# A hybrid encoder layer on one Trainium2 core: the gates' projection of the last 384 tokens moved into attention's steps

## The chip, the cores and the metric

The kernel runs on one core of a Trainium2 chip. The metric is the time of one execution in microseconds of device time; lower is better. The engines are called by the profile's names: PE (TensorE), PEld (its weight loads), DVE (VectorE), ACT (ScalarE), POOL (GpSimd), SP (SyncE, whose queue issues most of the transfers here).

## The reference

One layer: a norm, one projection of 1152 tokens (1024 of a prompt, 8 streams of 16 new ones) into q, k, v of an attention, into the inputs of a gated delta rule, and into two gates of 1024 channels each; then both token mixers, the merge, an output projection and an MLP. Cut to what matters here:

```
h = _rms_norm(x, norm_mix_pre)
p = h @ w_in
qa, ka, va, qkv_b, z_b, a_b, b_b, gate_a, gate_b = jnp.split(p, split_at, axis=-1)
# prompt: 64-frame chunks, each reads itself and the 8 chunks before it
sc = jnp.einsum('blhd,bmhd->bhlm', qc, kb) * scale + bias
p = jax.nn.softmax(sc, axis=-1)
return jnp.einsum('bhlm,bmhd->blhd', p, vb)
# streams: 16 new frames read a cache of 512 keys and values and themselves
k_all = jnp.concatenate([cache_k, ka], axis=1)
...
merged = jax.nn.sigmoid(gate_a) * y_a + jax.nn.sigmoid(gate_b) * y_b
```

The gates are needed only at the merge, long after attention.

## The kernel before, in words

The stages follow each other with a barrier between: norm and first slabs, input projection, attention, delta rule, tail (merge, output projection, MLP). Each engine runs a list of its own, in order; semaphores are the only ties between the lists.

**Input projection** (`stage_in_proj`). The output columns are taken in 44 slabs of 128 channels; the last 16 of them are the gates. A product in split precision takes three matmuls: a slab of weights is loaded by SP (`load_slab`, 512 KB), copied to a rounded high part by ACT (`split_hi`, line 101), and the low part is the difference, made by POOL (`split_lo`, line 106). PE then runs, for each of three groups of 384 tokens, 8 chunks of the contraction times three matmuls (`slab_products`, line 116: 24 matmuls of 128x384 to a group). DVE copies the PSUM bank out (line 482), ACT stores the slab to `proj` in HBM. Raw, high and low part have two buffers each.

**Attention** (`stage_attention`). First "PRE": PE transposes v, k and the bias into place, SP loads the relative bias and the first two streams' caches. Then one loop over `st`, the step, written once for each engine: 8 chunks of 128 queries, each of 9 units u: 8 heads and, as the ninth, one stream of 16 rows over its cache. Step `st` of PE does, in this order: the scores of heads st and st+1 where st is even in its chunk (`scores_pair`, line 980) or of the stream (lines 991, 994); the transposes of the probabilities of unit st-3 (`turn`, line 1006); the values of unit st-5 (`values_pair`, line 1033, for two heads at once; `values_stream`, line 1047); and a side job (line 1021: one of four transposes of a stream's cached keys in head positions 3 to 6 of the chunk; line 1016 in position 7). ACT in step st: copies the transposed probabilities of unit st-3 out of PSUM (lines 819 and 822), the exponentials of unit st (line 847), the copy of the side job (line 836). DVE: scores to SBUF with bias and maximum (`soft`, line 884), output copies (line 917), reciprocal and scaling of unit st-1 (lines 905, 908). A chunk's keys are min(b+1, 5) blocks of 128. POOL has only masks to make ahead of the loop, and two copies of the bias (lines 786, 790), for which it waits; it is then free. The transposes of the next unit wait until ACT has copied those of the unit before, since `TR` is there once:

```
pe.wait_ge(tr_read, tiles(u - 1) + 1)
pe.wait_ge(p_scaled, u + 1)
```

Of the kernel before, what the change touches and what calls it, by code (L numbers as in the profile page):

```python
# [45 lines left out]
WRING = 2  # L46
SLAB = 4 * DC * P
# [62 lines left out]
def slab_products(pe, w, s, x_hi, x_lo, out, chunks, tokens):  # L110

    n = 3 * len(chunks)
    k = 0
    for c in chunks:
        for a, b in ((w.lo, x_hi), (w.hi, x_lo), (w.hi, x_hi)):
            last = pe.matmul(out, a[s][:, c, :], b[:, c, tokens], start=k == 0, stop=k == n - 1)  # L116
            k += 1
    return last
# [7 lines left out]
def stage_norm_in(env):  # L126
# [8 lines left out]
    with ExitStack() as c:  # L135
# [22 lines left out]
        def out_of(x_part, g):  # L158
            return x_part[:, 4 * (g % 2):4 * (g % 2) + 4, (g // 2) * P:(g // 2 + 1) * P]
# [120 lines left out]
        def _(pe):  # L280
            pe.sem_inc(w.prod, env.credit)

            def products(sl, g, part):

                tokens = slice(g * TG, (g + 1) * TG)
# [4 lines left out]
                for cc in range(part * DC // 2, (part + 1) * DC // 2):  # L290
                    for a, b in ((w.lo, env.x_hi), (w.hi, env.x_lo), (w.hi, env.x_hi)):
                        last = pe.matmul(env.ps[NTG * sl + g][:, 0:TG], a[sl][:, cc, :], b[:, cc, tokens],
                                         start=cc == 0 and a is w.lo, stop=cc == DC - 1 and a is w.hi and b is env.x_hi)
# [28 lines left out]
def stage_in_proj(env):  # L322

    nc, I = env.nc, env.inp
    with ExitStack() as c:
# [32 lines left out]
        HALF = NS // 2  # L358
        CREDIT = env.credit

# [26 lines left out]
        def _(act):  # L387
# [14 lines left out]

            def plain(a, b):
# [24 lines left out]
            plain(NZ // 2 + 2, HALF - 1)  # L428
            for s in range(2):
                evacuated(HALF - 1, s)  # L430
                store(act, HALF - 1, s)
# [4 lines left out]
        def _(dve):  # L436
# [38 lines left out]
            def plain(a, b):  # L475
                with dve.Fori(a, b) as i:
                    for s in range(2):
                        dve.wait_ge(sent[s], 16 * i + 16)
                        for g in range(NTG):
# [3 lines left out]
                                            ps[3 * s + g][:, 0:TG]).then_inc(free, 1)  # L483

            plain(1, NA // 2)
# [54 lines left out]
            plain(NZ // 2 + 2, HALF)  # L540

        @block.tensor
        def _(pe):
            pe.wait_ge(ab_land, 16)
            for g in range(NTG):
                if g == 2:
                    pe.wait_ge(ab_read, 2)
                for k in range(2 * DC):
                    part = (env.x_lo, env.x_hi)[k // DC]
                    last = pe.matmul(rows[g][32 * (k % 4):32 * (k % 4) + 32, 0:TG], wab[:, k % DC, :],  # L550
                                     part[:, k % DC, g * TG:(g + 1) * TG].bitcast(F32), start=k < 4, stop=k >= 2 * DC - 4)
# [8 lines left out]
            with pe.Fori(1, HALF) as i:  # L560
                for s in range(2):
                    pe.wait_ge(w.lo_made, 2 * i + s + 1 + WRING)
                    for g in range(NTG):
                        m = 3 * (2 * i + s) + g
                        pe.wait_ge(free, m + 1)
                        last = slab_products(pe, w, s, env.x_hi, env.x_lo, ps[3 * s + g][:, 0:TG],
                                             range(DC), slice(g * TG, (g + 1) * TG))
                        last.then_inc(prod, 1)


def stage_attention(env):
# [11 lines left out]
    k_l0, v_l0, k_l1, v_l1 = sems(env, "a", "k_cache_landed0", "v_cache_landed0", "k_cache_landed1",  # L583
                                  "v_cache_landed1")
    k_landed, v_landed = (k_l0, k_l1), (v_l0, v_l1)
    rb_in, ext_out, hank_in, sb_in, picked = sems(env, "a", "rb_in", "ext_out", "hank_in", "sb_in", "picked")
    far_made, = sems(env, "a", "far_made")
# [6 lines left out]
    with ExitStack() as c:  # L594
# [20 lines left out]
        hank = kt[0][:, :, :].rearrange("p a b -> p (a b)").rearrange("p (h m) -> p h m", m=2 * P)  # L615
# [11 lines left out]
        S = [c.enter_context(nc.psum_tensor(f"a_S{i}", [P, 1024], F32)) for i in range(2)]  # L627
        TR = c.enter_context(nc.psum_tensor("a_TR", [P, 1024], F32))
        TK, O = (c.enter_context(nc.psum_tensor(f"a_{name}", [P, 512], F32)) for name in ("TK", "O"))
# [9 lines left out]
        banks = [S[0][:, 0:512], S[0][:, 512:1024], S[1][:, 0:512], S[1][:, 512:1024]]  # L639
# [13 lines left out]


# [30 lines left out]
        def _(sp):  # L685
# [4 lines left out]
            sp.dma_start(hank, overlap).then_inc(hank_in, 16)  # L690
            def load_k(b):
                if b >= 2:
                    sp.wait_ge(tk_made, side["K", 4 * (b - 2) + 3] + 1)
                sp.dma_start(kc[b % 2][:, :, :], I["cache_attn_k"][0, b].rearrange("(t p) h d -> p t (h d)", p=P)
                             ).then_inc(k_landed[b % 2], 16)

            def load_v(b):
                if b >= 2:
                    sp.wait_ge(av_made, group(stream(b - 2)) + 1)
                sp.dma_start(vc[b % 2][:, :, :], I["cache_attn_v"][0, b].rearrange("(t p) h d -> p t (h d)", p=P)  # L700
                             ).then_inc(v_landed[b % 2], 16)

            for b in range(2):
                load_k(b)
                load_v(b)
            sp.wait_ge(pre_d, (NPRE) // 2)
            sp.wait_ge(pre_a, (NPRE + 1) // 2)
            for h in range(AH):
# [5 lines left out]
            for name, src in (("k", k_out[:, half, :]), ("v", vt[:, NPT, :])):  # L714
# [5 lines left out]
                         tail_out[HIST:ROWS, :]).then_inc(saved, 16)  # L720
            for a, ts in ((0, TP), (P, 0)):
                sp.dma_start(env.c0[:, :, a:a + P], env.proj[3 * AW:3 * AW + CONV, ts:ts + P].rearrange(
                    "(c p) t -> p c t", p=P)).then_inc(env.c_in, 16)
            for b in range(2, NB):
                load_k(b)
                load_v(b)
            sp.wait_ge(saved, 16 * 6)
# [125 lines left out]
        def _(dve):  # L853
# [69 lines left out]
            for st in range(STEPS):  # L923
# [19 lines left out]
                if 0 <= u < NU:  # L943
                    recip(u)
# [1673 lines left out]
```

## Time and profile before

| | |
|---|---|
| median of 3 runs | 2033.51 us (2029.74 to 2036.84) |
| profiled execution, first to last instruction | 2028.7 us |
| granted PE clock, mean | 0.988 |
| PE busy | 1945.0 us (96%) |
| DVE, ACT, POOL busy | 746.8, 634.4, 590.6 us |
| input projection, main loop | 68 to 594 us |
| attention: PRE, then the loop of steps | 595 to 610 us, 610 to 784 us |
| delta rule, tail (merge, projections, MLP) | from 784 us, from about 1000 us |

The profile gives no other time of the profiled execution than its span; the median lies 4.8 us above it (what lies around the span, and the spread of the runs). A busy PE is not PE at its peak: a row of one matmul is the time from its start to its end, and the next one starts before that end. What a matmul costs in a stream is the distance of two starts.

### The profile page before, as it was taken

The numbers are of one execution on the slowest core, as the hardware profiler recorded it, in microseconds if no ns is written. First come the engines' busy times: TensorE is split into PE (matmuls) and PEld (weight loads), VectorE is DVE, ScalarE is ACT, GpSimd is POOL, SyncE is SP. The second block draws the span as 40 slices with busy tenths as digits, with TensorE's granted clock in tenths as the row PEclk, the third lists the DMA queues.
The fourth block names the chain that finished last, engine by engine and source line by source line (L and its number), as shares of the span: only waits on it lengthen the run. The fifth ranks groups of instructions, "written<-read, shape, count | busy, mean of one in ns | idle before, by whom it ended". The sixth has DMA issues, their size and how long they took to land. (4 is left out here: it accounts for less than half of the span.)

```text
span 2028.7 us, 34282 instructions
## 1 busy us (share of the span) xinstructions
PE 1945.0 (96%) x14050; PEld 1759.9 (87%) x14050; DVE 746.8 (37%) x1482; ACT 634.4 (31%) x1283; POOL 590.6 (29%) x456
## 2 busy tenths in 40 slices
PE   7999999999998888899799999999999999999998
PEld 7899999999994566678699879999999999999997
DVE  5211777111125664565553182222222222222225
ACT  5101222100016664344443245222222222222222
POOL 3111111111132002543354144333333333333333
PEclk9999999999998998999899999999999999999999
DMA  4322223522227213131253232111111111111114
GB/s 119 108 89 88 76 88 118 209 88 88 88 97 238 92 64 84 44 96 39 62 158 105 104 125 88 47 43 42 42 42 42 42 42 42 42 42 42 42 60 169
DMA packets 159273, 169.22 MB, mean 83 GB/s; under 512 B 14187, under 2 KB 130043, under 8 KB 159150
## 3 DMA queue, kind: packets, MB, share of 16 engines
q1 hardware_dynamic: 152814, 141.52, 22.7%
q10 hardware_dynamic: 6336, 25.96, 3.2%
q8 instruction: 89, 1.46, 0.3%
q14 instruction: 34, 0.28, 0.0%
HBM read 126.84 MB, written 40.55 MB: 83 GB/s over the span
## 5 line engine op out<-in xcount | busy, mean ns | idle before, releaser
L2369 DVE TENSOR_TENSOR t_acc<-t_acc,t_B 128x512 f32<-128x512 f32 x252 | 173.3, 688 | 538.6 <-PE t_B L2475 538.6
L116 PE MATMUL i_ps<-x_hi,i_w_lo 128*128 128x384 f32 x1008 | 337.5, 335 | 0.0
L116 PE MATMUL i_ps<-x_hi,i_w_hi 128*128 128x384 f32 x1008 | 337.2, 335 | 0.0
L116 PE MATMUL i_ps<-x_lo,i_w_hi 128*128 128x384 f32 x1008 | 337.2, 335 | 0.0
L2462 PE MATMUL t_B<-t_merged_hi,t_wm_lo 128*128 128x384 f32 x768 | 256.9, 335 | 1.0 <-POOL t_wm_lo L2052 1.0
L2462 PE MATMUL t_B<-t_merged_lo,t_wm_hi 128*128 128x384 f32 x768 | 256.6, 334 | 0.0
L2462 PE MATMUL t_B<-t_merged_hi,t_wm_hi 128*128 128x384 f32 x768 | 256.6, 334 | 0.0
L106 POOL TENSOR_TENSOR i_w_lo<-i_w_raw,i_w_hi 128x1024 fp32r<-128x1024 f32 x44 | 105.4, 2395 | 433.4 <-ACT i_w_hi L101 433.4
L2052 POOL TENSOR_TENSOR t_wm_lo<-t_raw,t_wm_hi 128x1024 fp32r<-128x1024 f32 x49 | 118.8, 2425 | 295.9 <-ACT t_wm_hi L2127 295.9
L116 PEld LDWEIGHTS i_ps<-x_lo,i_w_hi 128*128 128x128 f32 x1008 | 189.8, 188 | 0.0
L116 PEld LDWEIGHTS i_ps<-x_hi,i_w_lo 128*128 128x128 f32 x1008 | 189.7, 188 | 0.0
L116 PEld LDWEIGHTS i_ps<-x_hi,i_w_hi 128*128 128x128 f32 x1008 | 189.6, 188 | 0.0
L2086 POOL TENSOR_TENSOR t_f_lo<-t_f,t_f_hi 128x384 fp32r<-128x384 f32 x96 | 97.5, 1016 | 212.6 <-ACT t_f_hi L2230 212.6
L101 ACT ACTIVATE i_w_hi<-i_w_raw 128x1024 fp32r<-128x1024 f32 x44 | 46.7, 1061 | 349.5 <-PE i_ps L116 324.4
L2127 ACT ACTIVATE t_wm_hi<-t_raw 128x1024 fp32r<-128x1024 f32 x49 | 51.4, 1051 | 316.6 <-PE t_B L2475 314.6
L482 DVE COPY i_out<-i_ps 128x384 f32<-128x384 f32 x78 | 43.5, 558 | 278.6 <-PE i_ps L116 278.6
L2462 PEld LDWEIGHTS t_B<-t_merged_hi,t_wm_lo 128*128 128x128 f32 x768 | 144.2, 188 | 1.8 <-POOL t_wm_lo L2052 1.3
L2462 PEld LDWEIGHTS t_B<-t_merged_lo,t_wm_hi 128*128 128x128 f32 x768 | 144.2, 188 | 0.6
L2462 PEld LDWEIGHTS t_B<-t_merged_hi,t_wm_hi 128*128 128x128 f32 x768 | 144.2, 188 | 0.0
L2475 PE MATMUL t_B<-t_wm_hi,t_f_lo 128*128 128x512 f32 x306 | 121.2, 396 | 0.0
L2475 PE MATMUL t_B<-t_wm_hi,t_f_hi 128*128 128x512 f32 x306 | 120.1, 393 | 0.0
L2475 PE MATMUL t_B<-t_wm_lo,t_f_hi 128*128 128x512 f32 x306 | 120.0, 392 | 0.0
(344 smaller groups left out, 3465.9 us busy)
## 6 DMA issues: line engine op xcount, KB each, us to landing
proj<-i_out ACTq DMA_DIRECT2D x44, 576.0 KB, 2.8
i_w_raw<-in_w_in SPq DMA_DIRECT2D x44, 512.0 KB, 3.9
t_raw<-in_w_up SPq DMA_DIRECT2D x32, 512.0 KB, 4.2
t_raw<-in_w_down SPq DMA_DIRECT2D x32, 512.0 KB, 3.6
t_gates<-proj SPq DMA_DIRECT2D x48, 192.0 KB, 2.7
a_k_cache<-in_cache_attn_k SPq DMA_DIRECT2D x8, 1024.0 KB, 6.1
a_v_cache<-in_cache_attn_v SPq DMA_DIRECT2D x8, 1024.0 KB, 5.3
d_c<-proj SPq DMA_DIRECT2D x3, 1536.0 KB, 7.6
```

Source lines behind the costliest of these rows:

```text
L101: act.activation(w.hi[s][:, :, :], w.raw[s][:, :, :], ACT.Copy).then_inc(w.hi_made, 1)
L106: pool.tensor_tensor(w.lo[s][:, :, :], w.raw[s][:, :, :], w.hi[s][:, :, :].bitcast(F32), ALU.subtract).then_inc(w.lo_made, 1)
L116: last = pe.matmul(out, a[s][:, c, :], b[:, c, tokens], start=k == 0, stop=k == n - 1)
L482: dve.tensor_copy(st[s][:, g * TG:(g + 1) * TG], ps[3 * s + g][:, 0:TG]).then_inc(free, 1)
L2052: pool.tensor_tensor(flat(lo), flat(raw[n % 2]), flat(h).bitcast(F32), ALU.subtract).then_inc(lo_made, 1)
L2086: pool.tensor_tensor(f_lo[j % 2][a][:, group(g)], f[e % 2][:, :], f_hi[j % 2][a][:, group(g)].bitcast(F32), ALU.subtract).then_inc(f_lo_ma ...
L2127: act.activation(flat(made_in(key)[0]), flat(raw[n % 2]), ACT.Copy).then_inc(hi_made, 1)
L2369: dve.tensor_tensor(a, a, B[(ND * j + d) % 4][:, :], ALU.add).then_inc(added, 1)
L2462: last = pe.matmul(B[5 + e % 3][:, 0:TG], p_[:, cc, :], q_[:, cc, group(g)], start=n == 0, stop=n == 3 * DC - 1)
L2475: done = pe.matmul(B[(ND * min(i, NP_ - 2) + d) % 4][:, :], p_[:, tile(t)], q_[:, cols], start=first and n == 0, stop=last and n == 5)
```

## The change

For the gates' 16 slabs the input projection now computes only the first two token groups (768 tokens, `KEPT`). The third group's normed input (`x_hi[2]`, `x_lo[2]`) stays in SBUF through attention, and its 16 slabs of 24 matmuls are placed in attention's steps 4 to 67, four steps to a slab: in the first three steps of a slab 3, 3 and 2 chunks of three matmuls, the first chunk ahead of `turn`, the rest behind it; in the fourth step none. The weights are loaded a second time (SP, one raw buffer), split by ACT in two halves, in the steps three and four of the slab before (for slab 0 in steps 1 and 2), and by POOL behind that; high and low part have two buffers. DVE copies each finished slab out of the bank `GP`, SP stores it.

Room for that: the streams' cached keys and values and the transposed keys have one buffer each instead of two, so each next load waits for the last reader of the one before; the two score tensors of 1024 columns become one of 1536, in which the outer 128 columns of both heads lie in one bank (`scores_at`), with one more wait of PE on itself; the load of the delta rule's first inputs (`c0`) moves behind the last gate. The second high and low buffers and the output tiles lie where the outputs saved early in attention lie, so slab 1 waits for `saved`.

The diff, cut to its core:

```
+KEPT = T - TG
@@ stage_in_proj: ACT, DVE and PE take the gates' slabs with two groups
+            def store_gates(i, s):
+                act.dma_start(env.proj[bass.ds((2 * i + s) * P, P), 0:KEPT], st[s][:, 0:KEPT]).then_inc(sent[s], 16)
-            plain(NZ // 2 + 2, HALF)
+            plain(GATES_AT, HALF, NTG - 1)
+            slabs(1, GATES_AT, NTG)
+            slabs(GATES_AT, HALF, NTG - 1)
@@ stage_attention: tiles
-        kc = [sb(f"k_cache{i}", [P, 4, AW]) for i in range(2)]
-        vc = [sb(f"v_cache{i}", [P, 4, AW]) for i in range(2)]
-        kt = [sb(f"k_cache_t{i}", [P, 4, REACH]) for i in range(2)]
+        kc, vc = sb("k_cache", [P, 4, AW]), sb("v_cache", [P, 4, AW])
+        kt = sb("k_cache_t", [P, 4, REACH])
-        S = [c.enter_context(nc.psum_tensor(f"a_S{i}", [P, 1024], F32)) for i in range(2)]
+        SB = c.enter_context(nc.psum_tensor("a_S", [P, 1536], F32))
+        NGATE, GSTEPS, GSTART = NSLAB[1], 4, 4
+        def gate_part(st):
+            n = st - GSTART
+            return divmod(n, GSTEPS) if 0 <= n < NGATE * GSTEPS else (None, None)
@@ SP
+            def load_gate_w(n):
+                if n:
+                    sp.wait_ge(w_lo_made, n)
+                sp.dma_start(w_raw[:, :, :], w_in[:, :, COL_GATE + n * P:COL_GATE + (n + 1) * P]).then_inc(w_landed, 16)
+            def store_gate(n):
+                sp.wait_ge(g_free, n + 1)
+                row = (NSLAB[0] + n) * P
+                sp.dma_start(env.proj[row:row + P, KEPT:T], g_out[n % 2][:, :]).then_inc(g_sent[n % 2], 16)
+            load_gate_w(0)          (ahead of the loads of bias_s and the stores of "saved")
+            for st in range(STEPS):
+                n, part_ = gate_part(st)
+                if part_ == 0 and n + 1 < NGATE:
+                    load_gate_w(n + 1)
+                if part_ == 2 and n:
+                    store_gate(n - 1)
+                b, h = divmod(st, STEP)
+                if h == 7 and b + 1 < NB:
+                    load_k(b + 1)
+                if h == 5 and 0 < b < NB:
+                    load_v(b)
@@ POOL, behind the two copies of the bias
+            for n in range(NGATE):
+                pool.wait_ge(w_hi_made, 2 * n + 2)
+                pool.tensor_tensor(w_lo[n % 2][:, :, :], w_raw[:, :, :], w_hi[n % 2][:, :, :].bitcast(F32), ALU.subtract
+                                   ).then_inc(w_lo_made, 1)
@@ ACT
+            def gate_high(n, half):
+                act.wait_ge(w_landed, 16 * n + 16)
+                if n >= 2:
+                    act.wait_ge(g_prod, n - 1)
+                if n == 1:
+                    act.wait_ge(saved, 16 * 6)
+                cs = slice(4 * half, 4 * half + 4)
+                act.activation(w_hi[n % 2][:, cs, :], w_raw[:, cs, :], ACT.Copy).then_inc(w_hi_made, 1)
             for st in range(STEPS):          (at the step's end)
+                if st in (1, 2):
+                    gate_high(0, st - 1)
+                n, part_ = gate_part(st)
+                if part_ in (2, 3) and n + 1 < NGATE:
+                    gate_high(n + 1, part_ - 2)
@@ DVE, at the end of a slab's third step
+            def gate_out(n):
+                dve.wait_ge(g_prod, n + 1)
+                dve.tensor_copy(g_out[n % 2][:, :], GP[:, 0:TG]).then_inc(g_free, 1)
@@ PE
+            def gates(n, cc):
+                if cc == 0:
+                    pe.wait_ge(w_lo_made, n + 1)
+                    if n:
+                        pe.wait_ge(g_free, n)
+                h, lo, xh, xl = w_hi[n % 2], w_lo[n % 2], env.x_hi[NTG - 1], env.x_lo[NTG - 1]
+                for a, b in ((lo, xh), (h, xl), (h, xh)):
+                    last = pe.matmul(GP[:, 0:TG], a[:, cc, :], b[:, cc, :],
             for st in range(STEPS):
+                n, part_ = gate_part(st)
                 ... (scores)
+                if n is not None and part_ < 3:
+                    gates(n, 3 * part_)
                 if 0 <= st - 3 < NU:
                     turn(st - 3)
+                if n is not None:
+                    for cc in range(3 * part_ + 1, min(3 * part_ + 3, DC)):
+                        gates(n, cc)
```

How it moves instructions, at the places that the prediction speaks of. First PE, from step 47 (head position 2 of chunk 5) into step 48: `a_S` are scores, `a_TR` the transposes, `a_O` values, `a_TK` the cached keys. Before:

```order
L980 MATMUL a_S<-k,q 128x512 x2
L980 MATMUL a_S<-k,q 128x128 x2
L1006 MATMUL a_TR<-ident,a_s_1667 128x128 x5
L1006 MATMUL a_TR<-ident,a_s 128x128 x5
L1033 MATMUL a_O<-a_p_t_1668,a_v_tok 64x128
```

and with the change, where step 48 begins with the first matmul of a new slab (its low part is `a_gate_w_lo_1797`):

```order
L1078 MATMUL a_S<-k,q 128x128
L1078 MATMUL a_S<-k,q 128x512 x2
L1078 MATMUL a_S<-k,q 128x128
L1109 MATMUL a_TR<-ident,a_s_1788 128x128 x5
L1162 MATMUL a_GP<-x_hi,a_gate_w_lo_1797 128x384
L1162 MATMUL a_GP<-x_lo,a_gate_w_hi_1795 128x384
L1162 MATMUL a_GP<-x_hi,a_gate_w_hi_1795 128x384
L1109 MATMUL a_TR<-ident,a_s 128x128 x5
L1162 MATMUL a_GP<-x_hi,a_gate_w_lo_1797 128x384
```

Between the transposes of step 47 and the first use of the new slab PE has nothing else in its list there. ACT in steps 46 and 47 with the change (`a_p_t` the copies of the transposes, `a_s` the exponentials):

```order
L888 ACTIVATE a_p_t_1790<-a_TR 128x512
L891 ACTIVATE a_p_t_1790<-a_TR 128x128
L925 ACTIVATE a_s,a_rsum<-a_s,a_nmax 128x640
L900 ACTIVATE a_gate_w_hi_1795<-a_gate_w 128x512
L888 ACTIVATE a_p_t<-a_TR 128x512
L891 ACTIVATE a_p_t<-a_TR 128x128
L925 ACTIVATE a_s,a_rsum<-a_s,a_nmax 128x640
L900 ACTIVATE a_gate_w_hi_1795<-a_gate_w 128x512
```

The two rows of line 900 are new; the second is the last of step 47. POOL's list, of which the first row of line 858 is that of slab 0:

```order
L851 COPY a_bias<-a_bias 128x8x384
L852 MEMSET a_bias 64x8x64
L855 COPY a_bias_s<-a_bias_s 128x384
L858 TENSOR_TENSOR a_gate_w_lo_1796<-a_gate_w,a_gate_w_hi_1794 128x1024
L858 TENSOR_TENSOR a_gate_w_lo_1797<-a_gate_w,a_gate_w_hi_1795 128x1024
```

The rows up to line 855 stood there before; the split of slab 0 comes behind them, though PE wants it in step 4.

## Rows read from the trace of the kernel before

**Rows 1.** The page: span, and busy time of each engine.

```profile
span 2028.7 us, 34282 instructions
PE 1945.0 (96%) x14050; PEld 1759.9 (87%) x14050; DVE 746.8 (37%) x1482; ACT 634.4 (31%) x1283; POOL 590.6 (29%) x456
```

**Rows 2.** Stretches: length; PE, PEld, DVE, ACT, POOL busy; PE's clock, DMA share, GB/s.

```profile
68.00:594.00 526.00, 526.00 (x3030) 525.69 (x3026) 164.06 (x277) 79.50 (x74) 96.44 (x41) 1.00 0.30 99
611.00:621.00 10.00, 7.40 (x37) 4.84 (x38) 6.13 (x34) 6.70 (x25) 8.67 (x20) 0.66 0.90 327
```

**Rows 3.** PE alone in attention's steps 8 to 75, and its longest wait there.

```profile
621.00:780.00 159.00, 138.68 (x1433) 0.99 0.31 100
...
PE a_TR L1006 <- ACT a_p_t L819: 8.1, 14, 0.7
```

**Rows 4.** The projection's matmuls (ns), splits and load of a slab; attention's side copy.

```profile
L116 PE MATMUL i_ps<-x_hi,i_w_hi x1008: 334/334/522, 68.9 to 593.7; 128*128 128x384 f32 x168
L101 ACT ACTIVATE i_w_hi<-i_w_raw 128x1024 fp32r<-128x1024 f32 x44 | 46.7, 1061 | 349.5 <-PE i_ps L116 324.4
L106 POOL TENSOR_TENSOR i_w_lo<-i_w_raw,i_w_hi 128x1024 fp32r<-128x1024 f32 x44 | 105.4, 2395 | 433.4 <-ACT i_w_hi L101 433.4
i_w_raw<-in_w_in SPq DMA_DIRECT2D x44, 512.0 KB, 3.9
...
L836 ACT ACTIVATE a_k_cache_t<-a_TK 128x512 f32<-128x512 f32 x32 | 19.1, 598 | 17.4 <-PE a_TK L1021 17.1
```

**Rows 5.** Timeline, steps 47 to 49: start us, us, engine, line, count [idle before].

```profile
708.57 1.35 PE L980 MATMUL a_S<-k,q 64*128 64x512 f32 x8
709.85 0.77 PE L1006 MATMUL a_TR<-ident,a_s 128*128 128x128 f32 x5
710.54 0.60 ACT L819 ACTIVATE a_p_t<-a_TR 128x512 f32<-128x512 f32 x1 [1.53 <-PE a_TR L1006]
711.20 0.77 PE L1006 MATMUL a_TR<-ident,a_s 128*128 128x128 f32 x5 [0.58 <-ACT a_p_t L819]
711.20 0.83 ACT L847 ACTIVATE a_s<-a_s,a_nmax 128x640 f32<-128x640 f32 x1
711.89 1.31 PE L1033 MATMUL a_O<-a_p_t,a_v_tok 128*64 128x128 f32 x20
712.01 0.59 ACT L819 ACTIVATE a_p_t<-a_TR 128x512 f32<-128x512 f32 x1
713.13 0.65 PE L1021 MATMUL a_TK<-ident,a_k_cache 128*128 128x128 f32 x4
713.72 1.35 PE L980 MATMUL a_S<-k,q 64*128 64x512 f32 x8
```

**Rows 6.** Attention's first steps: POOL's copies of the bias, PE at step 8.

```profile
616.91 2.75 POOL L786 COPY a_bias<-a_bias 128x3072 f32<-128x3072 f32 x1
620.37 0.50 POOL L790 COPY a_bias_s<-a_bias_s 128x384 f32<-128x384 f32 x1
623.31 0.48 PE L1006 MATMUL a_TR<-ident,a_s 128*128 128x128 f32 x1
```

**Rows 7.** PE's clock: after a wait in the tail, and by attention's 1.2 us wait.

```profile
1177.50 1.97 PE L2417 MATMUL t_B<-ident,t_y 128*128 128x128 f32 x8 [2.21 <-DVE t_y L2322]
...
1176.00:1177.00 1.00, 0.00 (x0) 1.00 0.00 0
1179.00:1180.00 1.00, 1.00 (x5) 0.50 0.84 315
1180.00:1181.00 1.00, 1.00 (x4) 0.63 0.36 143
...
740.00:742.00 2.00, 0.91 (x34) 1.00 0.00 0
```

**Rows 8.** Timeline of the projection: a slab's split on POOL, DVE beside it.

```profile
308.17 2.39 POOL L106 TENSOR_TENSOR i_w_lo<-i_w_raw,i_w_hi 128x1024 fp32r<-128x1024 f32 x1 [10.09 <-ACT i_w_hi L101]
308.26 2.85 DVE L525 TENSOR_SCALAR i_y<-i_raw_prompt,convw 128x1024 f32<-128x1024 f32 x1
```

More of the change, by code:

```diff
@@ L107, in split_lo, with slab_products @@
                        ALU.subtract).then_inc(w.lo_made, 1)
-def slab_products(pe, w, s, x_hi, x_lo, out, chunks, tokens):
+def slab_products(pe, w, s, x_hi, x_lo, out, chunks):
     n = 3 * len(chunks)
@@ L115, in slab_products @@
         for a, b in ((w.lo, x_hi), (w.hi, x_lo), (w.hi, x_hi)):
-            last = pe.matmul(out, a[s][:, c, :], b[:, c, tokens], start=k == 0, stop=k == n - 1)
+            last = pe.matmul(out, a[s][:, c, :], b[:, c, :], start=k == 0, stop=k == n - 1)
             k += 1
@@ L290, in products @@
                 for cc in range(part * DC // 2, (part + 1) * DC // 2):
-                    for a, b in ((w.lo, env.x_hi), (w.hi, env.x_lo), (w.hi, env.x_hi)):
-                        last = pe.matmul(env.ps[NTG * sl + g][:, 0:TG], a[sl][:, cc, :], b[:, cc, tokens],
-                                         start=cc == 0 and a is w.lo, stop=cc == DC - 1 and a is w.hi and b is env.x_hi)
+                    for a, b in ((w.lo, env.x_hi[g]), (w.hi, env.x_lo[g]), (w.hi, env.x_hi[g])):
+                        last = pe.matmul(env.ps[NTG * sl + g][:, 0:TG], a[sl][:, cc, :], b[:, cc, :],
+                                         start=cc == 0 and a is w.lo, stop=cc == DC - 1 and a is w.hi and b is env.x_hi[g])
                 if part == 1:
@@ L358, in stage_in_proj, with counts @@
         HALF = NS // 2
+        GATES_AT = NSLAB[0] // 2
         CREDIT = env.credit
+        def counts(g, groups):
+            return NTG - g if g == groups - 1 else 1
         @block.sync
@@ L427, in _ @@
                     store(act, i, s)
-            plain(NZ // 2 + 2, HALF - 1)
+            with act.Fori(GATES_AT, HALF - 1) as i:
+                for s in range(2):
+                    split_hi(act, w, i + 1, s)
+                    evacuated(i, s)
+                    store_gates(i, s)
             for s in range(2):
                 evacuated(HALF - 1, s)
-                store(act, HALF - 1, s)
+                store_gates(HALF - 1, s)
             act.wait_ge(env.v_in, 16)
@@ L478, in plain @@
                         dve.wait_ge(sent[s], 16 * i + 16)
-                        for g in range(NTG):
+                        for g in range(groups):
                             m = 3 * (2 * i + s) + g
@@ L559, in _, with slabs @@
             last.then_inc(ab_made, 1)
[L560 to L568, printed above, removed]
+            def slabs(a, b, groups):
+                with pe.Fori(a, b) as i:
+                    for s in range(2):
+                        pe.wait_ge(w.lo_made, 2 * i + s + 1 + WRING)
+                        for g in range(groups):
+                            m = 3 * (2 * i + s) + g
+                            pe.wait_ge(free, m + 1)
+                            last = slab_products(pe, w, s, env.x_hi[g], env.x_lo[g], ps[3 * s + g][:, 0:TG], range(DC))
+                            last.then_inc(prod, counts(g, groups))
+            slabs(1, GATES_AT, NTG)
+            slabs(GATES_AT, HALF, NTG - 1)
 def stage_attention(env):
@@ L652, in keys_of, with scores_at, stream_scores @@
             return b, h, n, (b - n + 1) * P
+        def scores_at(u, a, z):
+            first = 0 if u % 2 == 0 else 1536 - (keys_of(u)[2] * P if prompt(u) else KEYS)
+            return SB[:, first + a:first + z]
+        def stream_scores(u):
+            return (SB[:, 0:REACH], SB[:, REACH:KEYS]) if u % 2 == 0 else (SB[:, 1024:1536], SB[:, 1024 - P:1024])
         def turned_p(u):
@@ L1049, in values_stream @@
                 last.then_inc(av_made, 1)
+            def gates(n, cc):
[6 more added lines that the diff above has]
+                    last = pe.matmul(GP[:, 0:TG], a[:, cc, :], b[:, cc, :],
+                                     start=cc == 0 and a is lo, stop=cc == DC - 1 and a is h and b is xh)
+                if cc == DC - 1:
+                    last.then_inc(g_prod, 1)
             for st in range(STEPS):
+                n, part_ = gate_part(st)
                 if st < NU:
```

131 lines of the change are left out of this document (79 added, 52 removed).

## The prediction

> **What bounds the kernel now.** I read the page first, then busy time by stretches, the waits, the timeline of one pair of steps, and the granted clock around two waits. PE is busy for 96% of the span [rows 1]. In the projection it is busy in every one of 526 us [rows 2]: work removed there is time removed. In attention's steps it is not: 138.7 of 159 us, so 20.3 us are idle, the largest wait being that of the transposes for ACT's copy, 8.1 us in 14 recorded waits [rows 3]. That is what matmuls moved there can fill. In the steps PE and ACT go hand in hand: from the scores at 708.57 PE runs on until it waits 0.58 us for ACT's copy at 711.20, and ACT works off copy, exponential, copy behind PE's transposes [rows 5]. Neither can run a step ahead of the other, and the rest of the argument hangs on that.
>
> **Removed: 16 slabs x 24 matmuls.** 1008 x 3 of them start between 68.1 and 593.7 us [rows 2, 4]: 525.9 / 3024 = 0.174 us each, although a row of one shows 0.334. 384 x 0.174 = **66.8 us less**, if PE stays the bound. A gates' slab there now lasts 48 x 0.174 = 8.3 us; behind the end of a slab the next but one needs 1.06 us of ACT and 2.4 of POOL, and its load 3.9 [rows 4]. It fits, so the whole of it counts.
>
> **Added on PE.** The same 384 matmuls, 24 x 0.174 = 4.17 us to a slab, 66.8 in all. They fill PE's idle time: at most 20.3 us (I take it all, since nearly every wait lies behind a transpose next to which a chunk now stands). Had the waits stayed away, the change would so gain about 20.
>
> **The wait that comes with it.** PE's first matmul of slab n+1 is the first thing in its list in step 4n+8 but for scores, and it needs the low part. POOL makes that only after the second half of the high part, the last instruction of ACT's step 4n+7, behind that step's copy and exponential; and the copy waits for PE's transposes in step 4n+7. I follow it in steps 47 and 48, where the order shows nothing between transposes and slab on PE. From the start of the transposes (709.85 in [rows 5]): transposes 0.69 (the distance 711.20 to 711.89), ACT's copies to 711.20, 0.66, exponential to the next copy at 712.01, 0.81, half a slab rounded 0.53 (half of 1.06), POOL 2.39 [rows 4]: 5.1 us. PE is through after 0.69, so it stands **4.4 us**. The other positions leave PE something to do in between: scores 1.28, values 1.24, cached keys 0.59 [rows 5]; but a side copy on ACT costs 0.6 [rows 4], and ACT is up to 0.9 late by the first half a step earlier. Worked out in the same way for four slabs in a row (those that begin in steps 40, 44, 48, 52), from the end of the transposes on:
>
> - step 40: chain 6.0, PE's work 3.1 (values, keys, scores): wait 2.9
> - step 44: chain 5.4, work 1.5 (the streams' turn and scores): 3.9
> - step 48: chain 4.4, work 0: 4.4
> - step 52: chain 5.4, work 1.8 (values, keys): 3.6
>
> Mean 3.7; in the early chunks the exponentials are shorter, so 3.6. Queued behind it on PE are the step's transposes, for which ACT and DVE wait, and through them everything; nothing hides it. Slabs 2 to 15: 14 x 3.6 = **50 us**.
>
> **The start.** Slab 0 is wanted in step 4, but its split stands in POOL's list behind the copies of the bias, whose last ends at 620.87 [rows 6]; plus 2.39, the low part is there at 623.3. At that time PE of before has come to the transposes of step 8, 623.31 [rows 6]. The change has then before it slab 0 (4.2), what PE did in steps 4 to 8 (an estimate from 7.4 us busy in 611 to 621 at clock 0.66, [rows 2]: 4.5 at full clock) and slab 1's wait (4.4): **13.1 us** later in step 8. The wait of slab 1 for the saved outputs ends inside that.
>
> **The clock.** PE stood 2.21 us in the tail before 1177.50, and its granted clock was 1.00 before, 0.50 (1.2 GHz) in 1179 to 1180, and 1.00 again from about 1180.4 [rows 7]: 2.9 us of work at half speed, 1.45 us lost. After a wait of 1.2 us in attention it stayed 1.00 in 740 to 742 [rows 7]. Attention's new waits are 2.9 to 4.4 us, above the one that lost the clock. I price each at that one loss, 14 x 1.45 = **20 us**; the bounds are 0 and twice that, the clock of attention's first steps having stayed low for longer (0.66 on average over 10 us, [rows 2]). The Trainium skill (TensorE: Matmul & The Clock Gate, section on HAM oscillation) has a kernel whose wait in every turn of a loop halves the clock every time; by it all 14 waits pay, by the 1.2 us row none would. The trace speaks for the skill from 2.2 us on.
>
> **At nothing.** ACT's 32 halves and DVE's 16 copies are on the way only as far as counted above: they are busy for 6.7 and 6.1 of 10 us in the first steps [rows 2]. The single cached buffers: keys are loaded in position 7 and wanted in position 3, five steps of over 2.3 us later, values later still, against an estimated 8 us for 1 MB, twice the 3.9 of a slab of 512 KB [rows 4]; if that cover went, a late load would stop PE in the side job. The far scores' wait on PE itself has two matmuls of 512 columns in front of it. Changing between kinds of matmul: scores, transposes and values follow without a gap [rows 5], so 0; the upper bound is a drained pipe (0.334 - 0.174 = 0.16) for some 80 pieces, 13 us. The delta rule's first load has twelve steps left to land in.
>
> **Sum**, against the profiled span: -66.8 + 13.1 (steps to 8) + 15 x 4.17 = 62.6 + 50 - 20.3 = +38.6; with the clock +59. The median of the runs stands 4.8 above the span, so 2033.5 + 59 = **2092 us**.
>
> **Rivals.**
> 1. The waits come but the clock holds, or PE loses little in it: +38.6, 2072. For it: attention's present waits never cost the clock after step 8. Against: rows 7.
> 2. Faster. The split is ready in time, because PE, held by ACT now and then, is the later of the two and ACT does its halves in idle time. Then -66.8 + 13.1 + 62.6 - 20.3 = -11.4: 2022. It decides at a mean wait of 11.4 / 14 = 0.8 us a slab. For it: ACT is busy for 6.7 of 10 us [rows 2], and POOL has nothing else to do there. Against: ACT's list ties the half to the transposes of the very step before, and POOL's 2.4 us alone exceed what PE has left to do in most positions.
> 3. Worse: POOL's splits hold DVE. A scaling of one 128x1024 tile took DVE 2.85 us, ending 0.55 after POOL's split had ended that began just before it [rows 8]. Attention's scaling (line 908) is such an operation; where it falls into a split it comes up to 2.4 us late, and if PE's transposes wait for it in each slab, 15 x 2.4 = 36 more: 2128. Against: the transposes take it two steps later, and PE stands during the split anyway. By the Trainium skill (GPSIMD Engine Reference, section 1, Specifications) the interfaces to SBUF are shared by both engines; that agrees with rows 8 and would put this rival's delays into every slab.
> 4. That the work isn't moved as said: the order shows it moved, so no chance.
>
> **Numbers.** Forecast 0.58; rival 1 0.20; rival 2 0.10; rival 3 0.10; 0.02 for a balance of smaller waits that ends within 0.3% (6 us, what a measurement of this kernel tells from no change). Faster 0.10, same 0.03, slower 0.87. The range holds the forecast with the clock's upper bound and some of the 13 us for switches, and rival 1 with shorter waits: 2052 to 2122.
>
> **What would show it.** Projection: PE busy throughout, ended 67 us earlier, near 527. Attention's steps: from about 543 to 843, 300 us where they took 174 (280 without loss of the clock); PE idle before the low part's matmul for POOL, 15 or 16 times, of 2.9 to 4.4 us (one of over 8 at step 4), some 55 to 60 in all; the wait for ACT's copy gone from three steps in four; clock at 0.50 for some us behind most waits. If PE's waits for POOL sum to under 12 us, the theory is wrong and the kernel faster.

## The result and the profile after

The changed kernel takes 2095.7 us (median of 4 runs, 2095.2 to 2099.2) against 2033.2 for the kernel before on the same chip (2029.7 to 2036.8): a ratio of 1.0311, 95% interval 1.0296 to 1.0326. It is slower by 62 us, where +59 was forecast. From here on, line numbers are those of the changed kernel: the gates' matmuls in attention are L1162, ACT's halves L900, POOL's subtraction L858, the transposes L1109.

The page first (it answers to [rows 1]), span and engines: PE is as many instructions, in a longer span.

```profile
span 2093.5 us, 34428 instructions
...
PE 1963.9 (94%) x14050; PEld 1780.3 (85%) x14050; DVE 755.9 (36%) x1482; ACT 653.9 (31%) x1315; POOL 628.4 (30%) x472
...
L1162 PE MATMUL a_GP<-x_hi,a_gate_w_lo 128*128 128x384 f32 x128 | 59.3, 463 | 62.7 <-POOL a_gate_w_lo L858 62.7
```

Then the stretches (columns as in [rows 2]): the shortened projection, and attention's steps.

```profile
68.00:527.00 459.00, 459.00 (x2641) 459.00 (x2640) 155.13 (x261) 79.50 (x74) 96.12 (x41) 1.00 0.32 107
...
543.00:840.00 297.00, 228.85 (x1812) 180.78 (x1814) 117.10 (x369) 128.92 (x326) 47.82 (x40) 0.89 0.34 103
```

The projection is still packed to its last microsecond, and ends 67 us earlier: the first scores start at 542.9 us, where they started at 610.4. Attention's steps now leave PE idle for 68.2 of 297 us, and the mean granted clock in them is 0.89 [rows 3: 0.99]. From the first scores to the last turned tile of the streams they took 173.4 us (610.4 to 783.9), and now 305.4 (542.9 to 848.3): 132.0 more, against 67.5 less in the projection, so +64.5 of the span's growth of 64.8. (The medians grew by 62.5; the profiled execution before was one of the quicker ones.)

The waits of PE in attention (us in all, times, longest; [rows 3] had ACT's copy at the top with 8.1):

```profile
PE a_GP L1162 <- POOL a_gate_w_lo L858: 62.7, 16, 9.8
PE a_O L1150 <- ACT a_p_t L891: 1.2, 1, 1.2
PE a_O L1150 <- ACT a_p_t L888: 1.1, 1, 1.1
...
PE a_S L1094 <- ACT a_k_cache_t L914: 0.6, 1, 0.6
PE a_TR L1109 <- ACT a_p_t L888: 0.6, 1, 0.6
```

One wait has taken the place of most others, once in each of 16 slabs: between the first scores and the last turned tile PE was idle for 23.9 us before and is for 69.7 now, of which only 7.0 are not waits for POOL. In the timeline the first matmul of a slab carries it. These are slabs 0, 1, and 8 to 13:

```profile
556.55 0.69 PE L1162 MATMUL a_GP<-x_hi,a_gate_w_lo 128*128 128x384 f32 x1 [9.76 <-POOL a_gate_w_lo L858]
569.87 0.69 PE L1162 MATMUL a_GP<-x_hi,a_gate_w_lo 128*128 128x384 f32 x1 [2.67 <-POOL a_gate_w_lo L858]
...
684.82 0.45 PE L1162 MATMUL a_GP<-x_hi,a_gate_w_lo 128*128 128x384 f32 x1 [2.23 <-POOL a_gate_w_lo L858]
701.23 0.44 PE L1162 MATMUL a_GP<-x_hi,a_gate_w_lo 128*128 128x384 f32 x1 [2.72 <-POOL a_gate_w_lo L858]
719.18 0.44 PE L1162 MATMUL a_GP<-x_hi,a_gate_w_lo 128*128 128x384 f32 x1 [4.07 <-POOL a_gate_w_lo L858]
737.52 0.69 PE L1162 MATMUL a_GP<-x_hi,a_gate_w_lo 128*128 128x384 f32 x1 [4.70 <-POOL a_gate_w_lo L858]
757.99 0.69 PE L1162 MATMUL a_GP<-x_hi,a_gate_w_lo 128*128 128x384 f32 x1 [3.62 <-POOL a_gate_w_lo L858]
775.69 0.44 PE L1162 MATMUL a_GP<-x_hi,a_gate_w_lo 128*128 128x384 f32 x1 [2.60 <-POOL a_gate_w_lo L858]
```

Slabs 8 to 13 are the ones that begin in steps 36 to 56. A duration of 0.69 in place of 0.44 shows that the clock had already fallen when the matmul began; in the 0.44 rows it fell a moment later or not at all. How one such wait comes about stands in the timeline of steps 42 to 44 (rows of DVE and weight loads left out):

```profile
711.12 0.83 ACT L925 ACTIVATE a_s<-a_s,a_nmax 128x640 f32<-128x640 f32 x1
...
712.72 0.71 PE L1109 MATMUL a_TR<-ident,a_s 128*128 128x128 f32 x5
...
713.41 0.62 ACT L900 ACTIVATE a_gate_w_hi<-a_gate_w 128x512 fp32r<-128x512 f32 x1
...
713.93 0.59 ACT L888 ACTIVATE a_p_t<-a_TR 128x512 f32<-128x512 f32 x1
...
714.57 0.84 ACT L925 ACTIVATE a_s<-a_s,a_nmax 128x640 f32<-128x640 f32 x1
714.71 0.40 PE L1097 MATMUL a_S<-k,a_q_diag 128*32 128x128 f32 x8
...
715.85 0.63 ACT L900 ACTIVATE a_gate_w_hi<-a_gate_w 128x512 fp32r<-128x512 f32 x1
...
716.55 2.58 POOL L858 TENSOR_TENSOR a_gate_w_lo<-a_gate_w,a_gate_w_hi 128x1024 fp32r<-128x1024 f32 x1 [15.38 <-ACT a_gate_w_hi L900]
...
719.18 0.44 PE L1162 MATMUL a_GP<-x_hi,a_gate_w_lo 128*128 128x384 f32 x1 [4.07 <-POOL a_gate_w_lo L858]
```

From the transposes of step 43 (712.72) ACT goes through half, copy, exponential and second half (with a side copy of 0.60 ahead of them and two small output copies ahead of the second half) to 716.48, then POOL subtracts until 719.13. PE ended its last scores at 715.11 and stands for 4.07 us. POOL itself had been idle for 15.38 us: it is not the slow engine, it is handed its work last.

The start, in the timeline (it answers to [rows 6]): POOL's copies of the bias, slab 0's subtraction behind them, the transposes of step 8.

```profile
550.30 2.75 POOL L851 COPY a_bias<-a_bias 128x3072 f32<-128x3072 f32 x1
...
553.69 0.50 POOL L855 COPY a_bias_s<-a_bias_s 128x384 f32<-128x384 f32 x1
554.16 2.34 POOL L858 TENSOR_TENSOR a_gate_w_lo<-a_gate_w,a_gate_w_hi 128x1024 fp32r<-128x1024 f32 x1
...
570.99 0.41 PE L1109 MATMUL a_TR<-ident,a_s 128*128 128x128 f32 x1
```

And the clock, in short stretches of PE (length, PE busy, clock, DMA share, GB/s) around the waits that end at 684.82, 701.23 and 757.99:

```profile
684.00:686.00 2.00, 1.18 (x8) 0.97 0.10 6
686.00:688.00 2.00, 2.00 (x8) 0.50 0.93 232
701.00:705.00 4.00, 3.77 (x56) 1.00 0.50 133
...
757.00:758.00 1.00, 0.01 (x1) 0.78 0.00 0
758.00:761.00 3.00, 3.00 (x11) 0.51 0.65 172
761.00:762.00 1.00, 1.00 (x10) 1.00 1.09 306
```

Read in the same way in stretches of half a microsecond from 543 to 850, the clock is low for 68.5 us, in 53.3 of which PE is busy; I take it that this work would have lasted half as long at 2.4 GHz, so 26.7 us are lost. The kernel before had 8.9 such busy microseconds, 4.5 lost. The difference is 22 us. It is an estimate from above: the gates' matmuls start 0.32 us apart at the low clock (583.27, 583.59, 583.91) and 0.17 to 0.18 at the high one (761.08, 761.25, 761.43), a little less than a factor of two, which would give 20.

In the runs that follow, the busy time at low clock is read in the same way between the first scores and the last turned tile of each run, so that nothing of the delta rule behind it is counted.

### The profile page after: what moved, and what is told of

The parts are those of the page before. It is cut to its first block and busy times, and to the rows that moved or that the text cites. A ratio compares the mean times of both kernels' runs of the same rounds, so it can differ in the third digit from the quotient of the medians.

```text
span 2093.5 us, 34428 instructions
## 1 busy us (share of the span) xinstructions
PE 1963.9 (94%) x14050; PEld 1780.3 (85%) x14050; DVE 755.9 (36%) x1482; ACT 653.9 (31%) x1315; POOL 628.4 (30%) x472
## 3 DMA queue, kind: packets, MB, share of 16 engines
q1 hardware_dynamic: 171758, 153.06, 23.9%
q8 instruction: 93, 1.52, 0.3%
## 5 line engine op out<-in xcount | busy, mean ns | idle before, releaser
L117 PE MATMUL i_ps<-x_hi,i_w_lo 128*128 128x384 f32 x880 | 294.8, 335 | 0.0
L117 PE MATMUL i_ps<-x_lo,i_w_hi 128*128 128x384 f32 x880 | 294.6, 335 | 0.0
L117 PE MATMUL i_ps<-x_hi,i_w_hi 128*128 128x384 f32 x880 | 294.5, 335 | 0.0
L117 PEld LDWEIGHTS i_ps<-x_lo,i_w_hi 128*128 128x128 f32 x880 | 165.7, 188 | 0.0
L117 PEld LDWEIGHTS i_ps<-x_hi,i_w_hi 128*128 128x128 f32 x880 | 165.7, 188 | 0.0
L117 PEld LDWEIGHTS i_ps<-x_hi,i_w_lo 128*128 128x128 f32 x880 | 165.6, 188 | 0.0
L2249 ACT ACTIVATE t_wm_hi<-t_raw 128x1024 fp32r<-128x1024 f32 x49 | 51.4, 1052 | 316.1 <-PE t_B L2597 314.6
L1162 PE MATMUL a_GP<-x_hi,a_gate_w_lo 128*128 128x384 f32 x128 | 59.3, 463 | 62.7 <-POOL a_gate_w_lo L858 62.7
```

Of the source, the lines that this page charges most:

```text
L117: last = pe.matmul(out, a[s][:, c, :], b[:, c, :], start=k == 0, stop=k == n - 1)
L1162: last = pe.matmul(GP[:, 0:TG], a[:, cc, :], b[:, cc, :], start=cc == 0 and a is lo, stop=cc == DC - 1 and a is h and b is xh)
L2249: act.activation(flat(made_in(key)[0]), flat(raw[n % 2]), ACT.Copy).then_inc(hi_made, 1)
```

## The experiments

The theory: the late low part is the whole loss, 63 us of waits and 22 of clock behind them, against a gain of some 20 from the idle time that the moved matmuls fill; it is late because ACT's halves are the last thing in the two steps right before the slab. The rivals: the single buffers of the cache; the loads' place on SP's queue; the clock as something that goes with this stage whatever the waits; ACT's added work.

**The buffers alone.** The gates' third goes back to its own stage.

```diff
-        plain(GATES_AT, HALF, NTG - 1)
+        plain(GATES_AT, HALF, NTG)
```

(PE's loop over the slabs and ACT's stores likewise, and the gates' loads, halves, subtractions and matmuls are out of attention's steps.)

> The third of the gates' projection goes back to its own stage before attention; what stays of the change is the single buffers of the cache keys and values and the scores' shared bank. My theory puts the whole loss in the gates' slabs (waits 50 and the clock behind them) and nothing in the buffers: 2034 us, within 0.3% of the kernel before (2028 to 2040). The rival, that a part of the loss is the cache loads, now issued only when the one buffer is free, gives 8 waits of up to 3.6 us, so 2040 to 2063.

Measured: 2034.7 us, ratio to the kernel before 0.9999 (0.9983 to 1.0015). Buffers and shared bank cost nothing that can be measured, to about 3 us, so the loss of 62 belongs to the moved work. (The profiled execution was the slowest of the ten, 2040.6: its steps took 179.4 us, 6 more than before, with 20.1 us busy at low clock instead of 8.9. The waits hardly differ, PE is idle for 25.0 us there; why the clock was low for longer in this one execution, no run shows.)

**The gates' third left out.**

> This leaves out the computation of the gates' projection of the third group of tokens altogether: the projection is as short as in the changed kernel and attention carries no slab. What attention costs in the change beyond its old cost is then the changed kernel minus this one. If the projection's term is right (384 matmuls of 0.174 us), this is 66.8 below the kernel before: 1968 us (1962 to 1975). If the projection's end was covered by something else and less went away, it is nearer 1980.

Measured: 1968.5 us, ratio 0.9681 (0.9655 to 0.9708), 65.8 below the kernel before (the interval is 59 to 70). The removed term of 66.8 agrees. And with nothing to fill it, the old wait stands in PE's list as before:

```profile
PE a_TR L1098 <- ACT a_p_t L879: 8.1, 14, 0.7
```

**ACT's halves one step earlier.** Parts 1 and 2 of the slab before, in place of 2 and 3.

```diff
-                if part_ in (2, 3) and n + 1 < NGATE:
-                    gate_high(n + 1, part_ - 2)
+                if part_ in (1, 2) and n + 1 < NGATE:
+                    gate_high(n + 1, part_ - 1)
```

> Edit: ACT rounds the two halves of slab n+1 in steps two and three of slab n, not three and four; nothing else moves. Theory (PE's wait for POOL comes from the place of ACT's second half in its list): every low part is ready one step of 2.4 to 3 us earlier, so the 14 waits of slabs 2 to 15 fall from 50 us to about 11 in sum, the clock is kept in most slabs (23 us lost now), and the time falls from 2095.7 to about 2034 (2026 to 2046); the 9.8 us wait of slab 0 stays. Rival (the weight slab's transfer or POOL itself is late, and the place in ACT's list doesn't matter): the waits stay above 25 us in sum, ACT waits for the load in their place, 2065 or more.

Measured: 2038.1 us, ratio 1.0012 (1.0003 to 1.0022), 58 below the changed kernel. PE's waits for POOL:

```profile
PE a_GP L1162 <- POOL a_gate_w_lo L858: 23.9, 14, 9.0
```

From 62.7 to 23.9, and the busy time at low clock from 53.3 to 8.0: 38.8 + 22.7 = 61.5, where the steps became 59.7 shorter (305.4 to 245.7). The same instructions on the same engines, one step earlier: ACT's added work and the loads are not the cause.

**The first slab in step 8**, where step 4 was.

```diff
-        NGATE, GSTEPS, GSTART = NSLAB[1], 4, 4
+        NGATE, GSTEPS, GSTART = NSLAB[1], 4, 8
```

> Edit: the gates take steps 8 to 71 instead of 4 to 67. Theory (slab 0's split behind POOL's bias copies stops PE in step 4): the wait of 9.8 us at step 4 goes, since the low part is there by step 8; step 8 is reached 15 us earlier but slab 0 (4.2 us) and one full wait come later, so about 10 us less: 2086 (2082 to 2090); waits for POOL in slabs 1 to 15 stay at 50 to 56 us in sum. Rival (the start of attention is held by something else, the cached keys or the saved outputs): less than 3 us gained, 2093 or more.

Measured: 2097.6 us, ratio 1.0300 (1.0283 to 1.0318): no gain, a miss. The wait itself went as expected:

```profile
PE a_GP L1162 <- POOL a_gate_w_lo L858: 53.8, 15, 4.7
```

8.9 us less. But other waits grew (PE is idle for 5.2 us less in all: one wait for ACT's copy is now 2.5 us long), and the busy time at low clock grew from 53.3 to 71.7 us, which costs 9.2. One part of that lies at the start, where the clock is low for 13.7 us in either kernel. With the slab in step 4 PE spent most of that spell waiting (busy for 3.9 us), now it works in it (9.5). In the stretch around it, length, PE busy, clock, DMA share, GB/s, first the changed kernel, then this run:

```profile
545.00:560.00 15.00, 4.94 (x22) 0.54 0.75 250
...
545.00:560.00 15.00, 9.94 (x51) 0.57 0.79 263
```

That is 2.8 of the 9.2 us. The other 6.4 are in the later spells, which hold 12.8 us more of work although the waits for POOL there are about as long as before (52.9 and 53.8 us); no run here shows why the clock was low there more often. So the wait had stood in time that was worth less than its length, and the rest of the missing gain stays open.

**Both of these.**

> Edit: the two edits above together. Theory: their gains add, 2095.7 - 62 - 10 = 2024 (2014 to 2036), faster than the kernel before the change (2033.2), because now PE's idle time in attention is filled and little is given back. Rival (the idle time was never fillable, the gain of 20 us doesn't exist): no faster than 2033.

Measured: 2033.0 us, ratio 0.9991 (0.9980 to 1.0003), 5 us better than the earlier halves alone, 9 above the expectation. Of its waits for POOL these remained:

```profile
PE a_GP L1162 <- POOL a_gate_w_lo L858: 13.0, 12, 1.7
```

13.0 and 2.0 for the clock (12.9 us busy at low, less the 8.9 of the kernel before, halved) stand against 13.4 of other idle time that was filled (10.5 are left of 23.9): the move has just paid for itself. One step was not early enough. Here, behind the earlier halves, the first slab in step 8 did bring its 5 us.

**The clock kept in the wait.** 24 matmuls of 128 columns into an unused part of the gates' bank stand ahead of each wait from slab 1 on.

```diff
+                        for _ in range(24):
+                            pe.matmul(GP[:, TG:512], xh[:, 0, 0:P], xh[:, 0, 0:P], start=True, stop=True)
+                    pe.wait_ge(w_lo_made, n + 1)
```

> Edit: ahead of each wait for a slab's low part PE runs 24 matmuls of 128 columns (about 2 us) into columns 384 to 511 of the gates' bank, which nobody reads; no wait is removed. Theory (each wait of 2.2 to 4.7 us costs the clock, 23 us in all, on top of the wait itself): PE's idle time before POOL's part falls by the 2 us of each, the end of each wait stays where it is, the clock stays at 1.00 behind them, and the time falls by about 20: 2075 (2070 to 2082). Rival (the low clock costs nothing, because other engines set the pace there): 2093 to 2098.

Measured: 2085.1 us, ratio 1.0246 (1.0228 to 1.0263), 10.6 below the changed kernel where 20 were expected: outside the expected range of 2070 to 2082, but the rival (2093 or more) is out, though PE does 360 matmuls more. In 12 of the 16 slabs PE still stands until POOL is done; the busy time at low clock within attention fell from 53.3 to 23.6 us, worth 14.9, and attention's steps are 13.4 shorter (543.4 to the last scores at 825.8, where 542.9 to 838.7). So the clock's part of the loss is a real, separate price of the waits. It did not all come back, since waits of 1 to 2 us remained behind the added matmuls, and behind five of them, 1.02 to 2.08 us long, the clock still fell; two of the five:

```profile
642.11 0.69 PE L1165 MATMUL a_GP<-x_hi,a_gate_w_lo 128*128 128x384 f32 x1 [1.60 <-POOL a_gate_w_lo L858]
728.22 0.69 PE L1165 MATMUL a_GP<-x_hi,a_gate_w_lo 128*128 128x384 f32 x1 [2.08 <-POOL a_gate_w_lo L858]
```

**Slab 0 for all** (its loads, halves and subtractions after the first slab are gone as well).

```diff
-                    pe.wait_ge(w_lo_made, n + 1)
+                    pe.wait_ge(w_lo_made, 1)
-                h, lo, xh, xl = w_hi[n % 2], w_lo[n % 2], env.x_hi[NTG - 1], env.x_lo[NTG - 1]
+                h, lo, xh, xl = w_hi[0], w_lo[0], env.x_hi[NTG - 1], env.x_lo[NTG - 1]
```

> All 16 slabs multiply slab 0's two parts, so the same matmuls are issued, but the weights of 15 slabs are left out: no load, no halves on ACT, no subtraction on POOL and no wait for it after slab 0. The changed kernel without 53 us of waits and without the clock lost behind them, about 20: 2023 us (2016 to 2030). If the waits only stood in for other waits behind them (for the turned tiles' copies on ACT), it stays above 2035.

Measured: 2018.9 us, ratio 0.9930 (0.9902 to 0.9957), 77 below the changed kernel, and PE's only wait for POOL is slab 0's 9.3 us; 7.2 us are idle beside it. No other wait came up behind the removed ones.

**The load alone one step earlier.**

```diff
-                n, part_ = gate_part(st)
+                n, part_ = gate_part(st + 1)
                 if part_ == 0 and n + 1 < NGATE:
                     load_gate_w(n + 1)
+                n, part_ = gate_part(st)
```

> The changed kernel with each slab's load issued one step earlier and nothing else moved. The load lands in some 4 us there and ACT waits for one once, for 1.9 us; what is late is ACT's second half and POOL's subtraction behind it. So the waits for POOL stay at about 60 us and the time at 2096 us (2088 to 2100). The rival, that the loads' place on SP's queue is what makes the slabs late, gives 2035 to 2060.

Measured: 2096.2 us, ratio 1.0300 (1.0273 to 1.0326), waits for POOL 61.7 us in 16. ACT waits for a load once, for 1.6 us; the loads were not what made the slabs late.

**Halves two steps earlier, alone.** Parts 0 and 1; slab 0 still in step 4.

```diff
-                if part_ in (2, 3) and n + 1 < NGATE:
-                    gate_high(n + 1, part_ - 2)
+                if part_ in (0, 1) and n + 1 < NGATE:
+                    gate_high(n + 1, part_)
```

> The changed kernel with ACT's two halves of each slab two steps earlier (parts 0 and 1) and nothing else: the first slab still begins in step 4. The 15 later waits should go altogether, as they went from 13 us to none between the version with both edits and the best one (15 us there); only slab 0's wait of 9 us stays, behind POOL's copies of the bias. 2038 - 15 = 2023 us (2016 to 2030), 0.6% below the kernel before, and 5 above the same with the first slab in step 8 (2018). The rival, that slab 1's first half, now due in step 4, waits there for the stores of the outputs and holds ACT's copies, gives 2030 or more, with that wait in ACT's trace.

Measured: 2020.9 us, ratio 0.9937 (0.9915 to 0.9958).

```profile
PE a_GP L1162 <- POOL a_gate_w_lo L858: 10.8, 2, 9.9
```

Two lines, moved by two steps, are worth 75 us: the waits fell by 51.9 and the busy time at low clock by 49.5 (to 3.8), which is 24.8 more: 76.7 together, where the steps became 74.8 shorter. This and the run with slab 0 for all settle the theory: with the low part in time, a loss of 62 us turns into a gain of 14 or 15. The two lie 2 us apart, within their intervals, so the loads, halves and subtractions of 15 slabs cost nothing that can be measured once they are in time.

**All of it: halves two steps earlier, first slab in step 8, load one step earlier.**

> As in both early edits together (2033), and each slab's load issued one step earlier, its halves in parts 0 and 1: the 13 us of waits for POOL that were left in that trace (12, the longest 1.7 us) should go, and a little of the clock with them: 2019 us (2012 to 2027), 0.7% below the kernel before. The rival: the waits left are not what holds that version, but ACT's queue, on which each half stands ahead of the exponent and the turned copies; then it is 2030 to 2036 and PE's waits for ACT's copies grow by what POOL's shrink.

Measured: 2015.8 us (6 runs, 2012.1 to 2018.1), ratio 0.9908 (0.9887 to 0.9929): the fastest, 18.5 below the kernel before. In its timeline of one slab (its L901 is ACT's half, L859 the subtraction, L749 SP's issue of the load) the subtraction is done at 677.63, 1.1 us before PE's first matmul with it starts at 678.74, so there is little to spare:

```profile
669.66 0.63 ACT L901 ACTIVATE a_gate_w_hi<-a_gate_w 128x512 fp32r<-128x512 f32 x1
...
674.50 0.63 ACT L901 ACTIVATE a_gate_w_hi<-a_gate_w 128x512 fp32r<-128x512 f32 x1
...
675.21 2.42 POOL L859 TENSOR_TENSOR a_gate_w_lo<-a_gate_w,a_gate_w_hi 128x1024 fp32r<-128x1024 f32 x1 [11.74 <-ACT a_gate_w_hi L901]
...
677.65 0.37 SPq L749 DMA_DIRECT2D a_gate_w<-in_w_in  x1
```

In its stretch of attention's steps PE stands for only 8.3 of 217 us:

```profile
545.00:762.00 217.00, 208.66 (x1806) 162.18 (x1808) 116.43 (x368) 128.06 (x327) 47.66 (x40) 0.96 0.43 136
```

It lies 47.3 us above the run without the gates' third by the medians (51.4 by the steps of the two profiled executions, 225.5 and 174.1): of 66.8 us of matmuls 15 to 20 went into idle time.

**The same without the moved load.**

> The best version without its one moved load: first slab in step 8, halves in parts 0 and 1, the load still in part 0. ACT then reaches the first half about a step after the load was issued and stands waiting for the 4 us that it takes, with the exponents and the turned copies queued behind it: 1 to 2 us a slab on the path, 2016 + 15 to 30 = 2040 us (2025 to 2060), and ACT's wait for the load shows 15 times in its trace. The rival, that the load has slack there too, gives 2016, and then moving it did nothing.

Measured: 2017.9 us, ratio 0.9914 (0.9890 to 0.9938): the rival, not my theory. ACT does stand for the load (us in all, times, longest),

```profile
ACT a_gate_w_hi L900 <- DMA a_gate_w<-in_w_in: 12.6, 7, 3.3
```

but in 7 slabs, not 15, and in time that ACT had to spare: its waits for PE's transposes are 50.9 us here and 56.6 with the load moved. PE's list of waits hardly differs; it has one wait for POOL, of 0.9 us. The medians are 2 us apart, within the intervals; whether the moved load brings anything stays open. Against the run above with the halves two steps earlier and slab 0 still in step 4, the first slab in step 8 makes the steps 4.2 us shorter: 8.2 less idle, but 9.9 more busy at low clock, all of it in the spell at the start, which takes 5.0 back.

## Why the prediction came true, step by step

| term | predicted | measured |
|---|---|---|
| projection shorter | -66.8 | -67.5 (first scores); -65.8 (third left out) |
| step 8 later than before | +13.1 | +15.2 |
| waits of slabs 2 to 15 | 50 | 50.2 |
| their clock | 20 | 23 |
| idle time filled | -20.3 | -17.0 (idle beside the waits for POOL, 23.9 to 7.0); -19.7 as what is left of the balance |
| in all, against the run's median | +59 | +62.5 |

The balance of the steps: 66.8 of matmuls + 62.7 of waits + 22.2 of clock - 19.7 = 132.0. The last term is what is left, so the balance closes by construction. Read directly, 17.0 us of idle time were filled; of the 2.7 between, some 2 go if the low clock costs the factor of the matmuls' distances (0.32 to 0.175) in place of two.

- **The wait that comes with it** is the step on which the sign hung, and it held: a mean of 3.6 us, found from one pair of steps in the old timeline and POOL's 2.39. For the four slabs worked out one by one (steps 40, 44, 48, 52) 2.9, 3.9, 4.4 and 3.6 were forecast, and 2.72, 4.07, 4.70 and 3.62 came. All 14 lay between 2.23 and 4.71, wider than the forecast 2.9 to 4.4; the mean was right. The moved work itself held no surprise: the half took 0.62, a little more than half of 1.06 (0.53), and the subtraction 2.34 to 2.58.
- **The start** came out 2.1 us short. The term took slab 1's wait as 4.4 (it was 2.67) and the work around it at full clock, while the clock is low for 13.7 us from 545.9 on and again behind slab 1's wait: two errors that partly cancel. That a wait in slow time costs less than its length was seen only in the runs with the first slab in step 8.
- **The clock** was priced at one loss of 1.45 us for each of 14 waits. 12 of the 14 lost it; from 583 us on 46.1 busy microseconds ran at 0.50, 23 us in place of 20, so 1.9 for each that lost it: the number lost too high and the price too low, so that the 20 came out close partly by luck. By the Trainium skill (TensorE: Matmul & The Clock Gate, section on HAM oscillation) every turn of such a loop pays; the trace agrees for 12 of 14. The run with matmuls put into the wait shows that two thirds of this part (14.9 of 22.2 us) can be had back without an earlier end of the wait.
- **At nothing**: buffers and shared bank (in one run) and the loads' place on the queue (in another) cost nothing that can be measured; halves, subtractions and DVE's copies show no wait of PE once they are in time. The upper bound of 13 us for changes between kinds of matmul was not needed: with the clock taken at half, the moved matmuls added 64.1 us of busy time, under the 66.8 of their term. No run tests that cost by itself.
- **Rival 1** (the clock holds, 2072) fell: it held behind 2 waits of 14. **Rival 2** (the split is ready in time, 2022) describes no accident but the kernel with the halves two steps earlier, 2020.9; its price was right, its condition was not met by the change as it stands.
- **Rival 3** (POOL's splits hold DVE) was right in kind and wrong in place. DVE's scaling, L992, takes 0.55 us at the median; where it falls into a split it takes up to 2.6 [rows 8 showed such a pair], as in these rows of the timeline:

```profile
629.02 2.39 DVE L992 TENSOR_SCALAR a_s<-a_s,a_rinv 128x384 f32<-128x384 f32 x1
645.39 2.61 DVE L992 TENSOR_SCALAR a_s<-a_s,a_rinv 128x512 f32<-128x512 f32 x1
791.50 2.03 DVE L992 TENSOR_SCALAR a_s<-a_s,a_rinv 128x640 f32<-128x640 f32 x1
```

Seven of the 72 scalings were so stretched beyond 0.95 us, in 7 of the 16 splits and not in every slab, each while a split ran, and each ended within 0.4 us of the split's end. None reached PE, which stood for the same split anyway: its one wait for this line, 0.67 us at 545.30, was there before too. In the fastest version one still takes 2.56 us, beside POOL's copy of the bias, and PE's list has again the one wait of 0.7.

## What to carry to other kernels

When work is moved under another stage to fill its idle time, look first at the order in which its inputs are made: here the matmuls were free in part, and the last instruction of ACT's previous step, with POOL's 2.4 us behind it, cost 85 us in waits and clock, where the idle time gave 17 to 20. Count the producers' chain back from the step that needs it and place its first link a whole chain earlier, not one step; the memory for it was there. And price an idle time by the clock in which it stands: a wait in fast time costs its length and the slow work behind it, one in slow time costs less, since the work that takes its place runs slowly.

## What the runs showed of the hardware that was not expected

- The length of a wait does not alone decide whether the clock falls behind it. In the changed kernel it fell behind 2.23 us (684.82) and held behind 2.72 (701.23) and 2.60 (775.69); in the version with earlier halves it fell to 0.50 behind a wait of 1.89 us (604.87) and held behind 1.62, 1.58 and 1.52; with matmuls put into the wait it fell behind 1.60 (642.11), 1.27 (709.88) and 1.02 (597.09), and held behind 1.55 (582.07); in the kernel before it held behind four waits of 1.2. What the clock had been doing before, or what PE did around the wait, must count too; no run here takes that apart.
- A long wait at the start of attention (9.8 us) is worth less than its length, since it stands where the clock is low for some 14 us. With the first slab in step 8 the idle time fell each time and the busy time at low clock rose each time. From the changed kernel the steps became 3.2 us longer (5.2 less idle, 9.2 for the clock, of which 2.8 at the start); from the halves one step earlier 5.7 shorter (7.4 less idle, 2.4 for the clock); from the halves two steps earlier 4.2 shorter (8.2 and 5.0, all of it at the start).
